# Prompt attention: the turned probabilities of a pair's second head leave PSUM by VectorE instead of ScalarE

**Trace summary.** The page is one execution under the profiler, slowest core; times in us unless marked ns, Lnnn a source line. Parts: engine busy times, 40 slices in busy tenths (PEclk is TensorE's granted clock), DMA queues, the critical chain, the costliest instruction groups (busy, mean ns, idle before and its releaser), DMA issues.

```text
span 2714.4 us, 59473 instructions
## 1 busy us (share of the span) xinstructions
PE 2489.0 (92%) x24725; PEld 2297.9 (85%) x24725; DVE 1735.0 (64%) x3000; ACT 1137.8 (42%) x2198; POOL 290.9 (11%) x366
## 2 busy tenths in 40 slices
PE   5999998997888899999997979999998888899997
PEld 5999996675777758999996879999995667899997
DVE  6687876377454255787873137878755555777796
ACT  5354440332222204554451155544526874545452
POOL 3000000000232322000003030000003431100000
PEclk9999998998999799999998999999999998999998
DMA  5323321011000012233237312332224001132232
GB/s 193 113 80 96 105 89 63 32 63 47 3 3 3 6 62 90 76 105 104 94 107 189 93 67 82 111 102 95 94 72 140 2 17 57 68 94 87 85 114 74
DMA packets 49147, 215.47 MB, mean 79 GB/s; under 512 B 6256, under 2 KB 10480, under 8 KB 33168
## 3 DMA queue, kind: packets, MB, share of 16 engines
q1 hardware_dynamic: 41760, 178.54, 20.2%
q0 software_dynamic: 7184, 34.08, 4.3%
HBM read 202.49 MB, written 12.17 MB: 79 GB/s over the span
## 4 chain that ended last, share of the span: by engine, by line
PE 52%; DVE 7%; ACT 6%; issue 2%; POOL 2%; DMA 1%; DVEq 0%; POOLq 0%; ACTq 0%; SPq 0%
PE banks L759 22%; PE banks L720 16%; PE banks L922 2%; PE banks L894 2%; ACT arena L2118 2%; PE banks L910 1%; DVE ring_l L2280 1%; PE banks L1507 1%; PE banks L1435 1%; ACT arena L2069 1%; PE banks L776 1%; PE banks L1491 1%; ACT cmpb L2118 1%; PE banks L1408 1%; DVE rr L2337 1%
## 5 line engine op out<-in xcount | busy, mean ns | idle before, releaser
L759 PE MATMUL banks<-xop_h,ring_h 128*128 128x272 f32 x2296 | 663.6, 289 | 18.9 <-ACT banks L1854 8.1
L759 PE MATMUL banks<-xop_l,ring_h 128*128 128x272 f32 x2296 | 661.7, 288 | 0.0
L759 PE MATMUL banks<-xop_h,ring_l 128*128 128x272 f32 x2296 | 660.5, 288 | 0.0
L759 PEld LDWEIGHTS banks<-xop_h,ring_h 128*128 128x128 f32 x2296 | 434.0, 189 | 22.9 <-DVE ring_l L2280 5.2
L759 PEld LDWEIGHTS banks<-xop_h,ring_l 128*128 128x128 f32 x2296 | 433.8, 189 | 0.0
L759 PEld LDWEIGHTS banks<-xop_l,ring_h 128*128 128x128 f32 x2296 | 433.0, 189 | 0.0
L720 PE MATMUL banks<-hh,wh 128*128 128x272 f32 x1408 | 292.0, 289 | 1.1 <-DVE arena L2458 1.1
L720 PE MATMUL banks<-hl,wh 128*128 128x272 f32 x1408 | 291.1, 288 | 0.0
L720 PE MATMUL banks<-hh,wl 128*128 128x272 f32 x1408 | 289.0, 286 | 0.0
L1695 ACT ACTIVATE ring_h<-arena 128x512 fp32r<-128x512 f32 x328 | 205.8, 628 | 158.0 <-PE banks L759 56.5
L2280 DVE TENSOR_TENSOR ring_l<-arena,ring_h 128x512 fp32r<-128x512 f32 x328 | 225.3, 687 | 4.4 <-ACT ring_h L1695 3.2
(11 more groups left out here) (374 smaller groups left out, 4296.8 us busy)
## 6 DMA issues: line engine op xcount, KB each, us to landing
raw<-in_w_in SPq DMA_DIRECT2D x88, 1024.0 KB, 4.9
raw<-in_w_out SPq DMA_DIRECT2D x96, 384.0 KB, 3.1
raw<-in_w_out SPq DMA_DIRECT2D x32, 256.0 KB, 2.6
raw<-in_w_rk SPq DMA_DIRECT2D x8, 1024.0 KB, 4.9
arena<-in_pages_c POOLq DMA_DIRECT2D x32, 256.0 KB, 6.8
raw<-in_w_kv SPq DMA_DIRECT2D x6, 1024.0 KB, 5.1
raw<-in_w_v SPq DMA_DIRECT2D x4, 1024.0 KB, 5.2
raw<-in_w_o SPq DMA_DIRECT2D x4, 1024.0 KB, 4.9
```

The costliest lines, as they stand in the source:

```text
L759: ins = mm(pst[:, bank, 0:HALF], wt[:, w], x, start=first, stop=last, skip_group_check=True)
```

**Starting point.**

| what | value |
|---|---|
| median of 3 runs | 2707.4 us (2706.52 to 2710.49) |
| the profiled execution: its time, its span | 2716.05 us, 2714.4 us |
| busy in the stretch 2076 to 2200 us (124 us) | TensorE 110.85, ScalarE 104.75, VectorE 73.20, GpSimd 54.57 us |
| granted TensorE clock in that stretch | 0.99 of full speed |

**Task.**

```python
s = jnp.einsum('bkgqd,bknd->bkgqn', qi, k_cmp) - slopes * d_c.astype(jnp.float32)
p_c = jnp.where(ok_c, jax.nn.softmax(jnp.where(ok_c, s, NEG_INF), axis=-1), 0.0)
o_c = jnp.einsum('bkgqn,bknd->bkgqd', p_c, v_cmp)
...
p_s = jax.nn.softmax(jnp.where(d_s >= 0, s, NEG_INF), axis=-1)
o_s = jnp.einsum('bkgqs,bkqsd->bkgqd', p_s, vg)
...
p_w = jax.nn.softmax(jnp.where(ok_w, s, NEG_INF), axis=-1)
o_w = jnp.einsum('bkgqs,bskd->bkgqd', p_w, vw)
return gi[..., 0:1] * o_c + gi[..., 1:2] * o_s + gi[..., 2:3] * o_w
```

**Change tried.** ScalarE's `copies` keeps the first head's groups and the compressed group. The second head's groups are copied by VectorE in a new `copies_second(S - 2)`, which stands behind `negate(S)` and ahead of `take_out`. VectorE's loop gets one more turn, and `sample_maxes(0)` moves into it, between the copies of the last two rounds.

```diff
@@ scalar: copies(S)
-                for p in range(2):
-                    if qt < 2:
-                        act.wait_ge(turned, n + 1)
-                        act.activation(pt[p]...[:, :, 0:nk], pst[:, 6 + n % 2, 0:2 * nk]..., ACT.Copy)\
-                            .then_inc(turn_taken[n % 2], 1)
-                        n += 1
-                    else:
-                        for k in range(2):
-                            act.wait_ge(turned, n + 1)
-                            act.activation(pt[p][:, 512 * k:512 * k + nk], pst[:, 6 + n % 2, 0:nk], ACT.Copy)\
-                                .then_inc(turn_taken[n % 2], 1)
-                            n += 1
+                if qt < 2:
+                    act.wait_ge(turned, n + 1)
+                    act.activation(pt[0]...[:, :, 0:nk], pst[:, 6 + n % 2, 0:2 * nk]..., ACT.Copy)\
+                        .then_inc(turn_taken[n % 2], 1)
+                else:
+                    for k in range(2):
+                        act.wait_ge(turned, n + k + 1)
+                        act.activation(pt[0][:, 512 * k:512 * k + nk], pst[:, 6 + (n + k) % 2, 0:nk], ACT.Copy)\
+                            .then_inc(turn_taken[(n + k) % 2], 1)
+                n = turns_to(S + 1) - 1
                 act.wait_ge(turned, n + 1)
                 act.activation(ptc[0:64, S % 2, :], pst[0:64, 6 + n % 2, 0:P], ACT.Copy).then_inc(turn_taken[n % 2], 1)
@@ vector
+            def copies_second(S):
+                qt, n, pt = ROUND_TILES[S % 4], turns_to(S), ptS[S % 2]
+                nk = P * (qt + 1)
+                if S >= 2:
+                    dve.wait_ge(o_mm, S - 1)
+                if qt < 2:
+                    dve.wait_ge(turned, n + 2)
+                    dve.tensor_copy(pt[1]...[:, :, 0:nk], pst[:, 6 + (n + 1) % 2, 0:2 * nk]...)\
+                        .then_inc(turn_taken[(n + 1) % 2], 1)
+                else:
+                    for k in range(2):
+                        dve.wait_ge(turned, n + 3 + k)
+                        dve.tensor_copy(pt[1][:, 512 * k:512 * k + nk], pst[:, 6 + (n + k) % 2, 0:nk])\
+                            .then_inc(turn_taken[(n + k) % 2], 1)
-            for S in range(PAIRS + 1):
+            for S in range(PAIRS + 2):
                 if S < PAIRS:
                     maxes(S, 0)
-                if S >= 1:
+                if 1 <= S <= PAIRS:
                     factors(S - 1)
                 if S < PAIRS:
                     maxes(S, 1)
                     maxes(S, 2)
                     negate(S)
-                if S >= 6 and S % 4 == 2:
+                if S == PAIRS + 1:
+                    sample_maxes(0)
+                if S >= 2:
+                    copies_second(S - 2)
+                if S >= 6 and S % 4 == 2 and S < PAIRS:
                     take_out((S - 6) // 4)
-            sample_maxes(0)
```

More of the change, by code:

```diff
@@ L2126, in copies @@
                     act.wait_ge(o_mm, S - 1)
-                for p in range(2):
-                    if qt < 2:
-                        act.wait_ge(turned, n + 1)
-                        act.activation(pt[p].rearrange("p (k c) -> p k c", k=2)[:, :, 0:nk],
-                                       pst[:, 6 + n % 2, 0:2 * nk].rearrange("p (k c) -> p k c", k=2), ACT.Copy)\
-                            .then_inc(turn_taken[n % 2], 1)
-                        n += 1
-                    else:
-                        for k in range(2):
-                            act.wait_ge(turned, n + 1)
-                            act.activation(pt[p][:, 512 * k:512 * k + nk], pst[:, 6 + n % 2, 0:nk], ACT.Copy)\
-                                .then_inc(turn_taken[n % 2], 1)
-                            n += 1
+                if qt < 2:
+                    act.wait_ge(turned, n + 1)
+                    act.activation(pt[0].rearrange("p (k c) -> p k c", k=2)[:, :, 0:nk],
+                                   pst[:, 6 + n % 2, 0:2 * nk].rearrange("p (k c) -> p k c", k=2), ACT.Copy)\
+                        .then_inc(turn_taken[n % 2], 1)
[5 more added lines that the diff above has]
+                n = turns_to(S + 1) - 1
                 act.wait_ge(turned, n + 1)
@@ L2887, in take_out @@
                 dve.tensor_copy(oT[:, i, 0:SEQ], pst[:, 5, :]).then_inc(o_taken, 1)
-            for S in range(PAIRS + 1):
-                if S < PAIRS:
-                    maxes(S, 0)
-                if S >= 1:
[L2893 to L2897, removed]
-                if S >= 6 and S % 4 == 2:
-                    take_out((S - 6) // 4)
             def sample_maxes(u):
@@ L2933, in sample_factors @@
                 ins.then_inc(sample_ready, 1)
-            sample_maxes(0)
+            def copies_second(S):
[5 more added lines that the diff above has]
+                    dve.wait_ge(turned, n + 2)
+                    dve.tensor_copy(pt[1].rearrange("p (k c) -> p k c", k=2)[:, :, 0:nk],
+                                    pst[:, 6 + (n + 1) % 2, 0:2 * nk].rearrange("p (k c) -> p k c", k=2))\
+                        .then_inc(turn_taken[(n + 1) % 2], 1)
[5 more added lines that the diff above has]
+            for S in range(PAIRS + 2):
+                if S < PAIRS:
+                    maxes(S, 0)
+                if 1 <= S <= PAIRS:
+                    factors(S - 1)
+                if S < PAIRS:
+                    maxes(S, 1)
+                    maxes(S, 2)
+                    negate(S)
+                if S == PAIRS + 1:
[3 more added lines that the diff above has]
+                if S >= 6 and S % 4 == 2 and S < PAIRS:
+                    take_out((S - 6) // 4)
             sample_maxes(1)
```

**Estimate beforehand.** The prediction took a loop of ScalarE's exponentials and VectorE's factors, maxima and negation to pace the rounds. Lateness of 14 us, minus about one hidden, plus about one at the first maxima, gave +14 us: 2721.5 us, between 2713 and 2728.

**Outcome.** Slower: a run takes 0.76% more time than it did.

| kernel | median | range | ratio to before, 95% interval |
|---|---|---|---|
| before | 2708.94 us (4 runs) | 2706.52 to 2713.11 | |
| changed | 2732.39 us (4 runs) | 2729.77 to 2733.08 | 1.0076 [1.0061, 1.0091] |

The changed kernel is slower by 23.5 us between the medians. It was forecast to be slower by 14 us, and the time lies above the range of the forecast. The two profiled executions took 2716.05 and 2733.08 us: the traced one of before lost 4.3 us ahead of the prompt's attention and 2.1 us behind it, in code that the change leaves alone, so stretches inside the stage are compared here and not the spans.

The account below looks back on a forecast made before the run.

Parts of the forecast that it names:

- ScalarE's copies lay in a shadow: Second head's copies on ScalarE lie behind VectorE's work; removing them gains at most 0.4 us in four rounds.
- The lateness of the two copies: Compressed group waits for VectorE's copy: exponentials 0.8 us later in eight tile 3 rounds, 1.1 us in seven tile 2 rounds.
- The sum: Lateness of 14 us, about one hidden by GpSimd's stall, about one added by first maxima: +14 us, 2721.5 us.
- GpSimd's stall: In the round where GpSimd stalls on the gates' DMA, about one us of the added lateness is hidden.
- The end: The sampled sequences' first maxima, now behind a copy on VectorE, add about one us.
- The strongest other side: TensorE paces the rounds; freed ScalarE ends its waits, about 2 us in four rounds: about 2697 us; faster had chance 0.08.

**Why the forecast had the direction and missed the size.**

**The main cause.** The compressed group of a round can only be turned when the second head's selected group has left its PSUM bank. VectorE makes that copy behind its negation, and ScalarE, whose next exponentials stand behind the compressed group's copy, waits for the whole chain: between 2080 and 2210 us it waited 43.3 us for that group's turn. Behind TensorE's idle time in that chain its clock falls to about half in one round of four. With this one copy back on ScalarE in the rounds of tiles 3 and 2, and all else of the change in place, the kernel took 2713.8 us instead of 2732.4, a ratio to before of 1.0012 [1.0002, 1.0021] in place of 1.0076 [1.0061, 1.0091].

**ScalarE's copies lay in a shadow: right.** The forecast said that relieving ScalarE brings almost nothing, because the exponentials wait for VectorE's negation anyway. ScalarE's busy time in a group of four rounds fell from 17.68 to 14.87 us, and with the second head's selected group of tiles 3 and 2 back on it (16.11 us, still below before) a group took 20.42 us against 20.36: no gain.

**The lateness of the two copies: right, in mechanism and size.** The forecast said that VectorE's copies, which stand behind its negation, make the compressed group and so the exponentials late. Forecast were 0.8 us in tile 3's rounds and 1.1 us in tile 2's. Measured: with tile 2's copy given back, the group took 21.12 us, so tile 3 costs 0.76 us; with the whole change in place and the clock held up by matmuls put into TensorE's wait, the group took 22.16 us, so tile 2 adds 1.04 us.

**The step that failed: the clock was left as it was.** The sum took durations from rows at the full granted clock (0.99 in that stretch before) and let the added waits cost only their own length. But tile 2's wait grew from 0.34 to 1.65 us, and from there TensorE ran at 0.53 of full speed for about 7 us, that is, mostly at 1.2 instead of 2.4 GHz. 24 matmuls of the values took 2.83 us instead of 1.53, and TensorE came late to the next round. Ten transposes that nobody reads, put into that wait, kept the clock at 1.00 and shortened the group from 23.85 to 22.16 us: 1.69 us a group, nearly as much as both latenesses together (1.80), and the kernel took 2725.8 us. The Trainium skill's page "TensorE: Matmul & The Clock Gate", section "A second HAM failure mode: psum-queue depth-cycling", describes a kernel in which short idle spells of TensorE between groups of matmuls, while it cycles through PSUM banks, make the clock swing between its two levels. The trace agrees on the swing, with 1.00 ahead of the wait and 0.53 behind it; here one wait in each group brings it.

The trace of the kernel before already had such a fall, where TensorE waited for GpSimd once. Its values of the same tile one group earlier, then the wait and the values behind it:

```profile
2126.48 1.97 PE L1542 MATMUL banks<-arena 128*64 128x128 f32 x32
...
2148.73 0.44 PE L1507 MATMUL banks<-const,arena 128*128 128x128 f32 x2 [2.05 <-POOL arena L3130]
2149.10 2.62 PE L1542 MATMUL banks<-arena 128*64 128x128 f32 x32
```

The stretch behind the wait, in the columns of the windows above:

```profile
2148.73:2153.50 4.77, 4.77 (x43) 3.81 (x45) 3.90 (x12) 1.08 (x5) 2.81 (x6) 0.66 0.02 4
```

Behind a wait of 2.05 us the granted clock was 0.66, and 32 matmuls took 2.62 us instead of 1.97. The mean of 0.99 over the stage hid this.

**GpSimd's stall hid more than was said.** In one round GpSimd stops to move the sampled sequences' gates by DMA, and its products for the prompt come late; about 1 us of the change was forecast to hide there. Timeline of TensorE before, the scores of three successive rounds of tile 2:

```profile
2119.20 1.56 PE L1491 MATMUL banks<-arena 64*128 64x384 f32 x8
...
2139.55 1.56 PE L1491 MATMUL banks<-arena 64*128 64x384 f32 x8
...
2163.07 1.56 PE L1491 MATMUL banks<-arena 64*128 64x384 f32 x8
```

The same three rounds after:

```profile
2125.73 1.56 PE L1491 MATMUL banks<-arena 64*128 64x384 f32 x8
...
2149.57 1.56 PE L1491 MATMUL banks<-arena 64*128 64x384 f32 x8
...
2173.42 1.56 PE L1491 MATMUL banks<-arena 64*128 64x384 f32 x8
```

Before, the group in which GpSimd fetches the gates takes 23.52 us instead of 20.35: TensorE's wait of 2.05 us and the fall of the clock behind it. After, it takes 23.85 us like its neighbour, and TensorE does not wait for GpSimd in it: the 3.2 us vanish. In the kernel with the filled wait they came out again (25.3 us against 22.16), so the stage, from its first scores to the output projection, was 6.0 us shorter there than with the change as it is and not 9 (6.6 us between the medians); in that trace GpSimd also stood idle for 2.25 us for its first transfer, against 1.38 in the others, so the filling alone does not explain it.

**The end: right in direction, too small.** About 1 us was forecast for the sampled sequences' first maxima, which now stand behind a copy. From the last scores of tile 2 to the first matmul of the output projection the stage took 58.4 us before and 63.4 us after, 5.0 us more: 2.1 us until the sampled sequences' first turns, and 2.9 us behind them, where TensorE had been idle for 2.53 us instead of 1.20 and went on at a clock of 0.54, where it had been at 1.00. Timeline of TensorE after:

```profile
2245.69 1.76 PE L1507 MATMUL banks<-const,arena 128*128 128x128 f32 x7 [2.53 <-DVE arena L2918]
2247.38 4.95 PE L1569 MATMUL banks<-arena,sg 128*64 128x128 f32 x40
```

Before, the same two rows took 0.98 and 2.85 us. That the new order at the end makes these 5 us is read from the trace, and no run shows it by itself; with the second head's selected group of tiles 3 and 2 back on ScalarE 3.9 us of them remained.

**The sum from the trace.** From its first scores to the last scores of tile 2 the stage took 155.5 us before and 174.0 us after. Seven groups of lateness at 1.8 us are 12.6 us; the clock added about 2.1 us in the first group and 1.69 in each of the next four (8.9 us), but next to nothing in the last two, which took 22.25 and 22.34 us: there it was down for a shorter time (0.53 from 2190.10 to 2193.50 us, 0.57 from 2214.00 to 2218.00 us), which shorter waits of TensorE nearly made up for. The hidden stall takes off 3.2. This makes 18.3 us of the 18.5 measured. With the 5.0 us at the end it is the 23.5 us between the medians.

**The strongest other side** had TensorE pace the rounds, so that its waits for ScalarE would end. They did not: between 2080 and 2210 us its waits of 11.4 us for ScalarE's copies became 11.3 us for VectorE's and 2.1 us for ScalarE's, and the longest grew from 0.9 to 1.6 us.

**What to carry to other kernels.**

Ahead of moving an eviction to a less busy engine, ask which later instruction needs the freed buffer, and where the new engine stands in its own order at that moment: an engine that is idle on average may be the one that paces the loop just then. When a change lengthens a wait of TensorE, add to the wait what its matmuls would take at the lower clock level, and see in the granted clock of the stretch behind it whether they do; look also for a fall that the trace of before already shows behind some other wait. A probe that fills the wait with matmuls that nobody reads prices the two apart.

**What the runs showed of the hardware.**

TensorE's clock fell to 0.53 behind a single wait of 1.65 us, with no more than 0.35 us of idle shown ahead of it in that round, in a stretch where it was otherwise at work. It fell behind such a wait in all seven groups, in five of them for about 7 us, in the last two for about 3.4 and 4 us. In the kernel before it was at 0.66 behind a wait of 2.05 us for GpSimd; in the kernel with tile 2's copy given back, the wait at that place was 1.27 us and the clock stayed at 1.00. It held as well behind the waits of 1.04 us there, and of 0.92 us before.

The length of one wait does not settle it. At the end of the stage in the kernel before, the clock stayed at 1.00 behind a wait of 2.22 us:

```profile
2237.14 0.98 PE L1507 MATMUL banks<-const,arena 128*128 128x128 f32 x7 [2.22 <-DVE arena L2932]
2238.06 2.85 PE L1569 MATMUL banks<-arena,sg 128*64 128x128 f32 x40
```

```profile
2237.14:2242.70 5.56, 5.56 (x103) 4.05 (x103) 1.64 (x6) 1.53 (x6) 0.00 (x0) 1.00 0.01 3
```

What makes the difference between this wait and those of 1.65 us is not shown by these runs.

Work of no use (ten transposes, 1.26 us) in the place of the wait kept the clock up and made TensorE's busy time in a group fall from 21.34 to 19.58 us.
